# Rotary attention scores in two row groups, the mask added by VectorE, exponential from SBUF, the third gate in two parts

### What does this kernel compute?

```
n = rms_norm(x); z = n @ w_in        # glu a | glu b | q latent | kv latent | rotary key | 2 gates
y_conv = silu(layer_norm(depthwise31(a * sigmoid(b)))) @ w_pw
# latent attention, 8 heads, 128 no-position + 64 rotary features, chunks of 64 tokens
s = (q_nope . k_nope + rope(q_rope) . rope(k_rope)) / sqrt(192)
p = softmax(where(chunk_of_query >= chunk_of_key, s, -inf))
y_mla = (p @ v) @ w_o
h = x + (sigmoid(g_conv) * y_conv + sigmoid(g_mla) * y_mla) @ w_out
out = rms_norm(h + peer(rms_norm(h)))  # 8 heads pick 16 of 16384 one-neuron experts each
```

### What was edited?

Two heads' rotary queries (64 rows each) are stacked on the 128 partitions of `qpair`, and the rotary key is laid down twice, in rows 0 to 63 and 64 to 127 of `kpair`. The rotary matmuls of a pair of heads alternate between the two halves of the rows, which are two row groups of the array, each with contraction 64, and write different banks; the number of their calls stays 16. The mask leaves TensorE: its query side is turned once into `maskq` (128 x 16), and VectorE adds it in the pass that takes the maximum, writing the negated, masked scores to SBUF, from where ScalarE takes the exponential in place, with scale -1. The PSUM banks come free after VectorE's pass. Scores are one job per pair of heads: latent scores of the next pair's heads follow each turn of probabilities, the rotary ones of both heads stand at the end. The third gate's panel is split: half before the layer norm's mean and the first scores, half behind those scores. The sigmoids of the last two gates move behind attention, and the layer norm's root and activation to the second pair, in one piece ahead of its exponentials.

```
-GATE_BANK = (4, 0, 7, 6)
+GATE_BANK = (4, 0, 7, 1)
...
+    job(("mask",), [3], "act")
...
+    job(("scores", 0), [0, 1, 2, 3], "dve")
     job(("gate", 2), [GATE_BANK[2]], "dve", S_GATE + 5)
-    job(("lnmean",), [6], "dve")
-
-    def scores(h):
-        job(("scores", h), [2 * (h % 2), 2 * (h % 2) + 1], "act")
-
-    scores(0)
-    scores(1)
-    job(("lnvar",), [7], "dve")
-    for h in range(HEADS):
-        if h == 7:
+    for j in range(PAIRS):
+        job(("probsT", 2 * j), [4, 5], "act")
+        if j == PAIRS - 1:
             job(("gate", 3), [GATE_BANK[3]], "dve", S_GATE + 7)
-        job(("probsT", h), [4, 5], "act")
-        if h + 2 < HEADS:
-            scores(h + 2)
-        if h == 7:
+        job(("probsT", 2 * j + 1), [4, 5], "act")
+        if j == PAIRS - 1:
             job(("convout", 0), [2], "dve", S_CONVOUT + 1)
-        if h % 2:
-            for m in range(LC):
-                job(("attend", h // 2, m), [6 + m], "act")
+        if j < PAIRS - 1:
+            job(("scores", j + 1), [0, 1, 2, 3], "dve")
+        if j == 0:
+            job(("lnvar",), [7], "dve")
+        for m in range(LC):
+            job(("attend", j, m), [6 + m], "act")
...
-    qext = at("qext", [EXT, HEADS, P], 56)
+    qpair = at("qpair", [P, PAIRS, P], 56)
+    query_mask = at("query_mask", [CHUNKS, P], 58)
+    maskq = at("maskq", [P, CHUNKS], 58.5)
...
-    kext = at("kext", [EXT, T], 124)
+    kpair = at("kpair", [P, T], 124)
...
-    krot = at("krot", [P, KT, ROPE], 215)
+    krot = at("krot", [P, KT, 2, ROPE], 199)
...
+        wait_banks(pe, "mask")
+        pe.wait_ge(S["mask_in"], 16)
+        done(nc.tensor.transpose(ps[:, 3, 0:CHUNKS], query_mask[:], ident[0:CHUNKS, 0:CHUNKS]))
...
-        for g in range(2):
-            wait_banks(pe, "qrot", g)
-            turned(1 + g, [qrot[:, 4 * g + h, :] for h in range(4)])
+        wait_banks(pe, "qrot")
+        turned(1, [qrot[:, 2 * j:2 * j + 2, :].rearrange("p h r -> p (h r)") for j in range(PAIRS)])
...
-        gate(2, GATE_BANK[2])
-
+            turned(4 + g, [krot[:, t].rearrange("p n r -> p (n r)") for t in range(4 * g, 4 * g + 4)])
+        wait_banks(pe, "gate", 2)
+        whole_chunks(S_GATE + 4, nown, 0, GATE_BANK[2])
...
-        def scores(h):
-
-            wait_banks(pe, "scores", h)
+        def latent_scores(h):
+
+            if h % 2 == 0:
+                wait_banks(pe, "scores", h // 2)
             for half in range(2):
-                cols = slice(half * HALF, (half + 1) * HALF)
-                to = ps[:, 2 * (h % 2) + half, :]
                 for m in range(LC):
-                    mm(to, qlatT[:, m, h, :], ckvT[:, m, cols], start=m == 0, stop=False)
-                last = mm(to, qext[:, h, :], kext[:, cols], start=False, stop=True)
+                    mm(ps[:, 2 * (h % 2) + half, :], qlatT[:, m, h, :], ckvT[:, m, half * HALF:(half + 1) * HALF], start=m == 0,
+                       stop=False)
+
+        def rotary_scores(j):
+
+            for half in range(2):
+                for n in range(2):
+                    rows = slice(n * ROPE, (n + 1) * ROPE)
+                    last = mm(ps[:, 2 * n + half, :], qpair[rows, j, :], kpair[rows, half * HALF:(half + 1) * HALF], start=False,
+                              stop=True)
             done(last)
 
         for m in range(LC):
             for g in range(2):
                 wait_read(pe, "absorb", m, g)
                 wait_read(pe, "ckvT", m, g)
+        latent_scores(0)
+        latent_scores(1)
+        wait_read(pe, "qrot")
         for g in range(2):
-            wait_read(pe, "qrot", g)
             wait_read(pe, "krot", g)
-        pe.wait_ge(S["mask_in"], 32)
-        scores(0)
-        scores(1)
-        wait_banks(pe, "lnvar")
-        pe.wait_ge(S["lnsum_ready"], 2)
-        done(mm(ps[:, 7, 0:P], ones, lnsum[:, 1, :], start=True, stop=True))
-        for h in range(HEADS):
-            if h == 7:
-                gate(3, GATE_BANK[3])
+        rotary_scores(0)
+        whole_chunks(S_GATE + 5, nown, 4, GATE_BANK[2])
+
+        def probs_turned(h):
...
+        for j in range(PAIRS):
+            probs_turned(2 * j)
+            if j < PAIRS - 1:
+                latent_scores(2 * j + 2)
+            if j == PAIRS - 1:
+                gate(3, GATE_BANK[3])
+            probs_turned(2 * j + 1)
+            if j < PAIRS - 1:
+                latent_scores(2 * j + 3)
+                rotary_scores(j + 1)
+            if j == 0:
+                wait_banks(pe, "lnvar")
+                pe.wait_ge(S["lnsum_ready"], 2)
+                done(mm(ps[:, 7, 0:P], ones, lnsum[:, 1, :], start=True, stop=True))
...
-            sc.wait_ge(S["max_ready"], h + 1)
-            if h >= 2:
-                wait_job(sc, "probsT", h - 2)
-            ins = fn(probs[:, h % 2, :], ps[:, 2 * (h % 2):2 * (h % 2) + 2, :].rearrange("p a b -> p (a b)"), ACT.Exp,
-                     bias=col(C_MAX + h % 2), accum_out=col(C_SUM + h % 2))
-            read_out(ins, "scores", h)
+            if h % 2:
+                wait_read(sc, "scores", h // 2)
+            else:
+                sc.wait_ge(S["max_ready"], h // 2 + 1)
+            fn(probs[:, h % 2, :], probs[:, h % 2, :], ACT.Exp, scale=-1.0, bias=col(C_MAX + h % 2),
+               accum_out=col(C_SUM + h % 2)).then_inc(S["exp_ready"], 1)
...
+        for j in range(PAIRS):
+            for h in (2 * j, 2 * j + 1):
+                wait_job(sc, "probsT", h)
+                if j:
+
+                    wait_job(sc, "attend", j - 1, LC - 1)
+                read_out(fn(probsT[:, :, (h % 2) * P:(h % 2 + 1) * P],
+                            ps[:, 4:6, :].rearrange("p a (t q) -> p (a t) q", q=P), ACT.Copy), "probsT", h)
+            if j == 1:
+                root("lnvar_ready", 1, "lnrstd_ready", own_rs[:, 0:P])
                 sc.wait_ge(S["ln_ready"], 1)
                 silu(0, KC // 2)
-            if h + 2 < HEADS:
-                softmax(h + 2)
-            if h == 5:
                 silu(KC // 2, KC)
-            if h % 2:
-                for m in range(LC):
-                    wait_job(sc, "attend", h // 2, m)
-                    read_out(fn(flat(olatT[:, m, h - 1:h + 1, :]), ps[:, 6 + m, 0:2 * P], ACT.Copy,
-                                scale=vec[:, V_KG + m:V_KG + m + 1]), "attend", h // 2, m)
+            if j < PAIRS - 1:
+                softmax(2 * j + 2)
+                softmax(2 * j + 3)
+            for m in range(LC):
+                wait_job(sc, "attend", j, m)
...
+        for n in range(2, 4):
+            gate(n)
...
-        def row_max(h):
-            wait_job(v, "scores", h)
-            if h >= 2:
-
-                v.wait_ge(*read_at[("scores", h - 2)])
-            dv.tensor_reduce(col(C_MAX + h % 2), ps[:, 2 * (h % 2):2 * (h % 2) + 2, :].rearrange("p a b -> p (a b)"), AX.X, ALU.max,
-                             negate=True).then_inc(S["max_ready"], 1)
+        def masked(h):
+
+            if h % 2 == 0:
+                wait_job(v, "scores", h // 2)
+            by_chunk = [P, CHUNKS, CHUNK]
+            ins = dv.tensor_tensor_reduce(
+                probs[:, h % 2, :].rearrange("p (a b) -> p a b", b=CHUNK),
+                ps[:, 2 * (h % 2):2 * (h % 2) + 2, :].rearrange("p a (c b) -> p (a c) b", b=CHUNK),
+                maskq[:].unsqueeze(2).to_broadcast(by_chunk), -1.0, 3e38, ALU.add, ALU.min, col(C_MAX + h % 2))
+            if h % 2:
+                read_out(ins, "scores", h // 2)
+            else:
+                ins.then_inc(S["max_ready"], 1)
 
         def divide(h):
-            wait_read(v, "scores", h)
+            v.wait_ge(S["exp_ready"], h + 1)
...
+        wait_read(v, "mask")
+        masked(0)
+        masked(1)
         divide(0)
-        row_max(1)
-        wait_job(v, "lnvar")
-        read_out(dv.tensor_scalar(own_rs[:, 0:P], ps[:, 7, 0:P], 1.0 / D, EPS, ALU.mult, ALU.add), "lnvar")
-        wait_read(v, "lnvar")
-        dv.reciprocal(own_rs[:, 0:P], own_rs[:, 0:P]).then_inc(S["lnvar_ready"], 1)
-        for h in range(1, HEADS):
-            divide(h)
-            if h == 7:
-                biased(3)
-            if h + 1 < HEADS:
-                row_max(h + 1)
-            if h == 3:
+        biased(2)
+        divide(1)
+        for j in range(1, PAIRS):
+            masked(2 * j)
+            masked(2 * j + 1)
+            if j == 1:
+                wait_job(v, "lnvar")
+                read_out(dv.tensor_scalar(own_rs[:, 0:P], ps[:, 7, 0:P], 1.0 / D, EPS, ALU.mult, ALU.add), "lnvar")
+                wait_read(v, "lnvar")
+                dv.reciprocal(own_rs[:, 0:P], own_rs[:, 0:P]).then_inc(S["lnvar_ready"], 1)
+            divide(2 * j)
+            divide(2 * j + 1)
```

More of the change, by code:

```diff
@@ L25 @@
 HEADS = 8
+PAIRS = HEADS // 2
 NOPE, ROPE, VDIM = 128, 64, 128
@@ L32 @@
 KV = LORA + ROPE
-EXT = ROPE + CHUNKS
 KEYS = 128
@@ L96, in jobs @@
     job(("qup", 1), [6], "act")
+    job(("mask",), [3], "act")
     job(("qrope",), [7], "dve")
```

(109 more changed lines are left out.)

### What does the profiler show before the change?

How to read it: one execution, slowest core, us unless ns; L and a number is a source line. 1 busy time by engine, 2 the same in 40 slices (tenths; PEclk the granted TensorE clock), 3 DMA queues, 4 the chain that set the end, 5 groups by cost and what they waited for, 6 DMA issues and landing times.

```text
span 754.1 us, 9371 instructions; the slowest of 8 cores (751.6 to 754.1 us)
## 1 busy us (share of the span) xinstructions
PE 735.1 (97%) x3946; PEld 521.0 (69%) x3946; DVE 275.0 (36%) x731; ACT 150.8 (20%) x250; POOL 21.0 (3%) x23
## 2 busy tenths in 40 slices
PE   4989999999999999999999999999999999999996
PEld 4987674666564459999999999999444444444443
DVE  2794993422001149950016665665700000000002
ACT  3216424426210222000212322322100000000000
POOL 2220200000000000000000000000000000000000
PEclk9999999999999999999999999999999999999999
DMA  8997998000569897899998777777999999999960
GB/s 244 319 331 240 321 333 310 0 1 0 168 169 349 275 299 258 269 302 292 291 304 264 255 276 248 261 272 244 299 304 310 301 312 301 311 300 311 303 215 28
DMA packets 28616, 192.07 MB, mean 255 GB/s; under 512 B 3328, under 2 KB 3584, under 8 KB 6816
## 3 DMA queue, kind: packets, MB, share of 16 engines
q1 hardware_dynamic: 28576, 191.49, 78.6%
HBM read 190.95 MB, written 0.52 MB: 254 GB/s over the span
## 4 chain that ended last, share of the span: by engine, by line
PE 94%; DMA 5%; DVE 0%; SPq 0%; issue 0%; ACT 0%; DVEq 0%
PE ps L707 30%; PE ps L743 29%; PE ps L439 12%; DMA ring<-wfront 5%; PE ps L496 5%; PE ps L603 4%; PE ps L563 4%; PE ps L732 2%; PE ps L564 2%; PE ps L478 1%; PE ps L454 1%; PE ps L587 1%; PE ps L662 1%; PE ps L679 0%; PE ps L536 0%; PE ps L516 0%
## 5 line engine op out<-in xcount | busy, mean ns | idle before, releaser
L707 PE MATMUL ps<-xsT,ring 128*128 128x128 f32 x2048 | 232.8, 275 | 0.0
L707 PEld LDWEIGHTS ps<-xsT,ring 128*128 128x128 f32 x2048 | 230.3, 192 | 0.0
L743 PE MATMUL ps<-ring,hid 128*128 128x512 f32 (+1 forms) x520 | 219.9, 586 | 0.0
L743 PEld LDWEIGHTS ps<-ring,hid 128*128 128x128 f32 x520 | 98.7, 190 | 120.9 <-issue 120.5
L1328 DVE TENSOR_TENSOR h_own<-ps,h_own 128x512 f32<-128x512 f32 x1 | 0.7, 692 | 199.1 <-PE ps L743 199.1
L1067 DVE SCALAR_TENSOR_TENSOR conv<-u,vec,conv 128x128 f32<-128x128 f32 x240 | 65.3, 353 | 0.0
L949 ACT ACTIVATE hid<-ps 128x512 f32<-128x512 f32 x32 | 19.1, 598 | 190.5 <-PE ps L707 190.5
L478 PE MATMUL ps<-xgain,ring 128*128 128x158 f32 x256 | 37.1, 308 | 13.1 <-DMA ring<-wfront 13.1
L478 PEld LDWEIGHTS ps<-xgain,ring 128*128 128x128 f32 x256 | 36.4, 197 | 13.4 <-DMA ring<-wfront 13.3
L1299 DVE TENSOR_TENSOR same<-iota,selT 128x512 f16<-128x512 f16 x32 | 22.1, 689 | 64.8 <-PE ps L732 46.6
L767 ACT ACTIVATE stat<-stat 128x1 f32<-128x1 f32 (+2 forms) x6 | 1.2, 206 | 220.6 <-DVE stat L1031 220.5
(11 more groups left out here) (187 smaller groups left out, 493.9 us busy)
## 6 DMA issues: line engine op xcount, KB each, us to landing
ring<-utab SPq DMA_DIRECT2D x64, 1024.0 KB, 6.4
ring<-vtab SPq DMA_DIRECT2D x64, 1024.0 KB, 6.4
ring<-wfront SPq DMA_DIRECT2D x35, 1024.0 KB, 12.7
xall<-xall SPq DMA_DIRECT2D x8, 512.0 KB, 27.1
xtok<-xtok SPq DMA_DIRECT2D x8, 512.0 KB, 7.4
wkv<-wkv SPq DMA_DIRECT2D x1, 1280.0 KB, 22.6
ring<-wfront SPq DMA_DIRECT2D x2, 512.0 KB, 9.3
wq<-wq SPq DMA_DIRECT2D x1, 1024.0 KB, 30.0
```

The source lines that it names most:

```text
L707: last = mm(ps[:, bank, k * P:(k + 1) * P], w[:, c, k * P:(k + 1) * P], xsT[:, 4 * half + c, :], start=half == 0 and k == 0 and c == 0, st ...
L743: return mm(to, hid[:, a, :], rows[:, first:end], start=start, stop=stop)
```

### How fast was the old version?

| what | value |
|---|---|
| median of 3 runs | 754.86 us |
| the profiled execution, its own time | 755.7 us |
| its span, slowest core | 754.1 us (cores: 751.6 to 754.1) |
| granted TensorE clock, by core | 0.998 to 1.000 |
| PE busy | 735.1 us, 97% |
| DVE busy | 275.0 us, 36% |
| ACT busy | 150.8 us, 20% |
| POOL busy | 21.0 us, 3% |
| DMA moved | 192.07 MB, mean 255 GB/s |
| chain that ended last | PE 94%, DMA 5% |

### Faster or slower?

Run time went down by 0.58%.

| what | before | after |
|---|---|---|
| median of 6 runs | 755.09 us | 750.85 us |
| ratio after/before, 95% interval | | 0.9942 [0.9931, 0.9954] |
| the profiled execution, its own time | 755.7 us | 750.6 us |
| its span, slowest core | 754.1 us | 748.8 us |
| spans of all cores | 751.6 to 754.1 us | 746.5 to 748.8 us |

The ratio, worth 4.4 us, leaves out one run of each kernel that was far slower than its others (876.07 and 776.93 us); the medians of the other five are 754.86 and 750.60 us. From the page after (core 4): the engine's total, the slices as above, and the chain that ended last by engine and line, which answers to the earlier trace rows. L722 and L758 are now the hidden panels and the value tiles, L436 the panels from the ring.

A forecast was written before the change was run, and what follows sets the result against it. TensorE alone was taken to bound the kernel from 88 to 260 us. Rotary overlap 5.2 us, plus 0.3 for turns, less 0.3 for the first softmax and 0.5 for mode: 4.7 us less, 750.2 us, range 747.0 to 755.3.

The forecast's parts named there:

- staircase of five steps: Rotary matmuls of a pair: five steps of 0.43 us for eight records, in program order; 5.2 us saved over four pairs.
- full overlap: Rotary matmuls in two row groups: if they overlapped entirely, 6.9 us would be saved instead of 5.2.
- The array's mode: TensorE at the rotary matmuls: changing the array's mode eight times costs 0.5 us in all.
- The first softmax: After the first pair's scores: a 3.7 us chain, 3.4 covered by the gate's second half, so TensorE waits 0.3 us.
- The second pair: Root, activation (3.3 us) and three 1.28 us table loads precede its exponential; starting 4.5 us early, division should just end in time.
- Fewer turns of queries: Turns of queries on TensorE: four fewer save 0.4 us, where eight cost 0.87.
- the mask's turn: Turning the mask's query side once on TensorE costs 0.1 us.
- matmuls without a gap: From 88 to 260 us, attention included, the chain of waits is TensorE matmuls with no waits between.
- The saving did reach the end: Hidden and value stages behind attention are again TensorE, so what attention saves should arrive at the end whole.

### Why was the prediction right, and the step of it that missed?

It forecast 750.2 us, 4.7 less, and 750.85 us was measured, 4.2 less by the medians and 4.4 by the ratio 0.9942 [0.9931, 0.9954].

**The main cause: two row groups of the array work at the same time.** The eight rotary records of a pair of heads took 3.44 us before and take 1.92 us now. With both heads put into one row group, everything else kept, they took 3.63 us and the kernel 755.97 us, where the kernel before took 753.57 us on the same chip and the changed kernel, by its ratio, 749.2: the whole gain was gone. The trace of the changed kernel, one pair on core 4 (PEld is the weight load):

```profile
124.75 0.30 PEld L570 LDWEIGHTS ps<-kpair,qpair 64*128 64x128 f32 x4 [0.76 <-issue]
124.75 1.99 PE L570 MATMUL ps<-kpair,qpair 64*128 64x512 f32 x8
125.28 0.19 PEld L570 LDWEIGHTS ps<-kpair,qpair 64*128 64x128 f32 x2 [0.23 <-issue]
125.71 0.19 PEld L570 LDWEIGHTS ps<-kpair,qpair 64*128 64x128 f32 x2 [0.23 <-issue]
126.66 0.30 PEld L436 LDWEIGHTS ps<-ring,nown 128*128 128x128 f32 x2 [0.76 <-issue]
```

The eight matmul records end after 1.99 us, with the weights loaded two by two (four loads at the first step, two at each later one). Two matmuls start 6 or 7 ns apart, in four steps of 0.43 us (the first and the last 0.1 longer). The Trainium skill, "TensorE: Matmul & The Clock Gate", Part 3, says that matmuls in separate row groups start some 4 ns apart and run together; this trace agrees that they run together, and has 6 or 7 ns.

**The step that missed: how far they overlap.** The prediction let the two records of one call, which use the same group, stand in order with the next call's, and drew a staircase of five steps for eight records, which saves 5.2 us in all. The trace has four steps: 4 x 0.43 us a pair are saved, 6.9 us in all, the figure that the prediction gave for full overlap. With the calls put head by head, both of the first head's ahead of the second's, the overlap was the same, at 1.92 us a pair, and the kernel took 749.28 us; so it does not hang on calls of the two groups being neighbours. The same part of the Trainium skill says that matmuls start and end strictly in the program's order. With the calls head by head that would have made six or seven steps, and the trace has four. Here the measurement decides, as far as records that do not name their row group can.

**The array's mode: 0.5 us forecast, 1.57 measured.** At each pair the step before the rotary matmuls, the first and last steps of them and the step behind are each about 0.1 us longer, 0.39 us a pair. The forecast of 0.5 us for all of them came from no row. With all 128 rows used for the same matmuls these gaps were gone, and the kernel was at 754.90 us against 755.97 with 64 rows in one group (attention alone at 97.43 against 98.80). The Trainium skill, "TensorEngine Tiling (Array Packing)", Key Properties, says that changing the tiling mode drains the array; the gaps agree, and their price here is 0.39 us for a change there and back. This error and the last one nearly cancel, and that is luck: 6.9 - 1.6 is 5.3, and 5.2 - 0.5 was 4.7.

**The first softmax: right.** The chain after the first scores was put at 3.7 us, to be covered but for 0.3 us by the second half of the gate's panel. The trace shows 3.9 us from the end of the rotary block to the first turn, and a gap of 0.33 us; it charges 0.2 of them to VectorE's division, which TensorE waits for. With the panel whole ahead of the scores TensorE waited 4.2 us, its granted clock fell to 0.50 for a while, and the kernel took 755.88 us where the changed one is at 749.2: the split is what makes the new order bearable. So attention sums up: 6.88 saved, less 1.57 for the mode and 0.36 for the first turn and its wait, is 4.95 us against 4.97 measured on every core.

**The second pair: right, with more room than thought.** Root, activation and table loads were to end just in time. On core 4:

```profile
157.76 3.19 ACT L882 ACTIVATE conv<-conv,vec 128x128 f32<-128x128 f32 x8
...
160.97 1.28 ACT L876 ACT_TABLE_LOAD   x1
...
162.26 1.15 ACT L876 ACTIVATE probs<-probs,stat 128x1024 f32<-128x1024 f32 x1
...
163.73 0.75 DVE L1175 TENSOR_SCALAR probs<-probs,stat 128x1024 f32<-128x1024 f32 x1
...
166.06 1.04 PE L591 MATMUL ps<-tabs,probs 128*128 128x128 f32 x8
```

The activation ends at 160.95, the table of the exponential is loaded by 162.25, and the division of the fifth head ends at 164.5 us, 1.6 us before its probabilities are turned at 166.06. TensorE waits for none of it.

**Fewer turns of queries: the saving was right, the mask's turn was priced too low.** Four turns fewer were to save 0.4 us and the mask's turn to cost 0.1. From the first turn of queries to the third gate's panel the kernel took 7.09 us before and 6.69 after (medians of the cores), so 0.4 saved. From the first gate's panel to the second, where the mask is turned, it took 12.16 us before and 12.52 after, on every core: the turn costs 0.36 us, since the step before it and the step behind it are 0.1 us longer each. Between the two lies a wait of TensorE for VectorE, here on core 4, before and after, with the wait for the division as the last row:

```profile
PE ps L454 <- DVE qrot L1126: 0.4, 1, 0.4
...
PE ps L451 <- DVE qrot L1144: 1.1, 1, 1.1
PE ps L591 <- DVE probs L1175: 0.2, 1, 0.2
```

The prediction took this stretch to be matmuls without a gap. That held on core 0, whose rows it read, and on core 1; the other six cores waited there for 0.4 to 0.5 us before the change as well. After it seven cores wait 0.4 to 0.6 us, and core 4, the slowest, 1.1. VectorE was busy there for 24.4 of 26 us before already (core 0, 88 to 114 us), with the convolution's taps, and the rotary queries come when it has done them; why they come later on core 4 than on the others was not looked into. From the first gate's panel to the third's it was 26.72 us before and 26.65 after: 0.1 us and not 0.3.

Attention's 4.97 us, 0.1 in that stretch, 0.1 ahead of it and 0.2 behind attention make 5.3, and the cores' spans fell by 5.3 and 5.5 (the dies' medians, 753.1 to 747.8 and 752.4 to 746.9). The measured times fell by less, 3.5 to 5.2 us with a middle of 4.4. The two profiled executions differ by more than the kernels do: the one before took 755.7 us where the median was 754.86, the one after 750.6, which is the median. What differed between executions of one kernel was not looked into; within these two the stretch ahead of the first gate's panel varied most, from 85.3 to 88.3 us over the cores before and from 85.4 to 86.9 after. The saving did reach the end, as forecast: the stages behind attention took 542.7 and 542.5 us.

### What carries over to other kernels?

A float32 matmul of contraction 64 and 512 columns cost as much as one of contraction 128 (0.43 us a record in both), and became half as dear only when a second one in the other half of the rows ran beside it; collect such matmuls, since each change to that form and back cost about 0.4 us. This holds for a single small one too: one turn with 16 rows cost 0.36 us, nearly all that four turns fewer saved. A chain that crosses three engines needs TensorE work of its length put behind its start; without it the wait here was 4.2 us, and the clock's fall cost 2.7 us more. Before calling a stretch free of waits, look at more cores than the slowest: here six of eight had a wait where the slowest had none.

### What did the runs show of the hardware?

- Calls in two row groups overlapped fully whether their order in the kernel alternated or not (1.92 us a pair in both); this was not expected for calls that stand behind another call of the same group.
- In one wait of 4.2 us on TensorE, which had stood at 1.00 in the stretch before, the granted clock fell to 0.50 and stayed there for about 5.4 us of the work behind it (132.5 to about 137.9 us, worked out from the means of the stretches), at a price of 2.7 us. Waits of 0.3 to 0.5 us at the same place, and one of 1.1 us before the turns of the queries, left the clock at 1.00.
- The mode gaps appear also around the one turn with contraction 16 for the mask: 0.1 us before it and 0.1 us behind.
- Adding a mask in VectorE's pass for the maximum cost next to nothing: 1223 ns for the pass with the mask, broadcast over 64 keys, and 84 ns for the read of the accumulator behind it, 1224 ns without the mask, where no such read stands.
